# Odd attention layer: turning of tiles, attention cases and gate pieces interleaved over differently shared PSUM banks

## What was changed

The order string is new: the first two cases stand among the value pieces, five cases have one turning step ahead of their reciprocals and one behind them, and the last case stands with the last half piece of the gate. ScalarE's attention step is split at `R` as well, ahead of the diagonals. A case's first bank comes from banks 0, 2 and 4 in turn and its second from 1 and 3 in turn; gate pieces use bank 5 alone, value and q/k pieces still alternate between 4 and 5. Waits follow from that: the scores wait for the copy of the case two before, the gating waits for its gate piece, and the values' output is waited for where it is first read.

```diff
@@ attend_pe
+                    if name == "oo" and t >= 2:
+                        e.wait_ge(*on("weights by key", name, t - 2, 1))
                     for at, n, qs, keys, _, _ in case.parts:
...
+                    if name == "oo" and t == 2:
+                        e.wait_ge(*on("out", li["ov", 3], 1))
                     for hh in range(2):
                         e.wait_ge(*on("weights by key", name, t - 2, hh))
@@ attend_dve
+                    if name == "oo":
+                        e.wait_ge(*on("out", li["og", (t - 2) // 2]))
                     stt(e, case.out, o, 0.5, case.gate, MUL, MUL).then_inc(*up("V", "attended", name, t - 2))
@@ attend_act
                 if t < len(cases):
+                    if name == "oo":
+                        yield
                     for hh in range(2):
                         e.wait_ge(*on("one over sum", name, t, hh))
@@ odd layer
-        o_slots = [(B[0], B[1]), (B[2], B[3]), (B[6], B[7])]
...
-            return Case([("turned", "odd", 15 if hp == 2 else 2 * hp + 1), ("out", li["ov", 3], 1)], o_slots[hp % 3],
+            after = [("turned", "odd", 2 * hp + 1)]
+            if hp == 2:
+                after.append(("out", li["ov", 3], 0))
+            return Case(after, ((B[0], B[2], B[4])[hp % 3], (B[1], B[3])[hp % 2]),
...
-        ODD = "." * 16 + ".QQ" * 8 + "Q" + ".AR" * 8 + "AOAOOO"
+        ODD = "." * 16 + ".QQ.Q.QQ.AR.QQ.AR...." + "AQRQ." * 5 + "AR." + "AOAOOO"
...
+        def odd_bank(u):
+            return B[5] if ODDP[u][0] == "og" else B[4 + u % 2]
+
         def odd_free(u):
-            name, j = ODDP[u]
-            return ("out", li[name, j], u % 2) if name == "ov" else ("out", li[name, j])
+            name, j = ODDP[u - 1 if ODDP[u][0] == "og" else u - 2]
+            return ("out", li[name, j], 1 if ODDP[u][0] == "og" else u % 2) if name == "ov" else ("out", li[name, j])
@@ oddp_pe (and the same bank in oddp_act and oddp_dve)
-                p, b = li[name, j], B[4 + u % 2]
+                p, b = li[name, j], odd_bank(u)
                 if u >= 2:
-                    e.wait_ge(*on(*odd_free(u - 2)))
+                    e.wait_ge(*on(*odd_free(u)))
@@ odd_act
-            walk(ODD, bulk=oddp_act(e), A=attend_act(e, "oo", o_cases, o_z), O=out_act(e, "oo", 8))
+            walk(ODD, reciprocals=True, bulk=oddp_act(e), A=attend_act(e, "oo", o_cases, o_z), O=out_act(e, "oo", 8))
```

## The computation

```python
def moba_layer(x, norm_w, w_in, q_norm, k_norm, w_out, pos):
    h = rms_norm(x, norm_w)
    proj = jnp.einsum("bsd,df->bsf", h, w_in)
    q, k, v, g = split_cols(proj, (MOBA_WIDTH,) * 4)          # 4 x 1024
    q = partial_rope(rms_norm(q.reshape(Bsz, S, 16, 64), q_norm), pos)
    k = partial_rope(rms_norm(k.reshape(Bsz, S, 16, 64), k_norm), pos)
    v = v.reshape(Bsz, S, 16, 64)
    o = moba_attention(q, k, v).reshape(Bsz, S, 1024) * jax.nn.silu(g)
    return x + jnp.einsum("bsf,fd->bsd", o, w_out)
```

## Baseline

| what | value |
|---|---|
| median of 3 runs | 2069.17 us (2066.06 to 2069.47) |
| the profiled execution's own time | 2067.1 us |
| its span in the profile | 2065.1 us |
| granted TensorE clock, mean | 0.969 |
| TensorE matmul busy | 1926.7 us, 93% |
| VectorE busy | 1298.2 us, 63% |
| ScalarE busy | 927.6 us, 45% |
| GpSimd busy | 98.3 us, 5% |
| chain that ended last | PE 78%, DVE 13%, ACT 4%, issue 3% |

### One profiled run, no edit

The page is one execution under the profiler, slowest core; times in us unless marked ns, Lnnn a source line. Parts: engine busy times, 40 slices in busy tenths (PEclk is TensorE's granted clock), DMA queues, the critical chain, the costliest instruction groups (busy, mean ns, idle before and its releaser), DMA issues.

```text
span 2065.1 us, 33768 instructions
## 1 busy us (share of the span) xinstructions
PE 1926.7 (93%) x14411; PEld 1766.6 (86%) x14411; DVE 1298.2 (63%) x1840; ACT 927.6 (45%) x1109; POOL 98.3 (5%) x76
## 2 busy tenths in 40 slices
PE   7899998999889999989999999999899999879777
PEld 7789998999888899978788888888799888779666
DVE  4974666555579547565454658888694567743653
ACT  4453344344344424344344446777565442524253
POOL 0000000000000000000101011111100001000200
PEclk9999999999899999989999999999899999989998
DMA  7321355555432224455555669999999655034310
GB/s 270 103 83 57 103 188 165 184 184 184 128 123 88 67 77 153 135 194 170 166 168 169 195 202 328 328 330 336 228 165 166 109 92 165 14 111 143 102 42 21
DMA packets 234965, 321.80 MB, mean 156 GB/s; under 512 B 6209, under 2 KB 173377, under 8 KB 234561
## 3 DMA queue, kind: packets, MB, share of 16 engines
q1 hardware_dynamic: 234064, 317.76, 51.1%
q10 hardware_dynamic: 752, 1.90, 0.3%
HBM read 317.01 MB, written 1.05 MB: 154 GB/s over the span
## 4 chain that ended last, share of the span: by engine, by line
PE 78%; DVE 13%; ACT 4%; issue 3%; DMA 1%; SPq 0%; DVEq 0%; ACTq 0%
PE b L363 77%; DVE s_arena L379 5%; DVE s_ring_lo L457 3%; ACT s_wh L388 2%; ACT s_arena L388 1%; DMA s_ring<-even_w_in 1%; DVE s_roots L379 1%; DVE s_arena L2172 1%; PE b L1841 1%; DVE s_arena L1310 0%; DVE s_arena L382 0%; DVE s_roots L401 0%; DMA s_ring<-w_in 0%; DVE s_roots L382 0%; DVE s_arena L2100 0%
## 5 line engine op out<-in xcount | busy, mean ns | idle before, releaser
L457 DVE TENSOR_TENSOR s_ring_lo<-s_ring,s_wh 128x2048 fp32r<-128x2048 f32 (+2 forms) x312 | 661.2, 2122 | 411.9 <-ACT s_wh L388 411.1
L388 ACT ACTIVATE s_wh<-s_ring 128x2048 fp32r<-128x2048 f32 (+1 forms) x328 | 574.2, 1752 | 271.0 <-PE b L363 266.6
L363 PE MATMUL b<-s_Hh,s_wh 128*128 128x256 f32 x1832 | 538.3, 294 | 13.9 <-DVE s_Hl L541 12.2
L363 PE MATMUL b<-s_Hl,s_wh 128*128 128x256 f32 x1832 | 524.6, 286 | 0.0
L363 PE MATMUL b<-s_Hh,s_ring_lo 128*128 128x256 f32 x1832 | 524.0, 286 | 0.0
L363 PEld LDWEIGHTS b<-s_Hh,s_wh 128*128 128x128 f32 x1832 | 357.9, 195 | 26.0 <-DVE s_Hl L541 13.5
L363 PEld LDWEIGHTS b<-s_Hl,s_wh 128*128 128x128 f32 x1832 | 358.0, 195 | 0.4
L363 PEld LDWEIGHTS b<-s_Hh,s_ring_lo 128*128 128x128 f32 x1832 | 357.6, 195 | 0.0
L363 PE MATMUL b<-s_wh,s_arena_r 128*128 128x512 f32 (+1 forms) x964 | 305.3, 388 | 3.2 <-DVE s_arena_r L2019 2.6
L363 PE MATMUL b<-s_arena_r,s_wh 128*128 128x256 f32 x1184 | 221.0, 287 | 14.0 <-ACT s_arena_r L388 5.9
L363 PE MATMUL b<-s_arena 64*64 64x64 f32 (+7 forms) x2440 | 203.7, 264 | 26.9 <-ACT s_arena L388 14.2
(11 more groups left out here) (178 smaller groups left out, 1854.5 us busy)
## 6 DMA issues: line engine op xcount, KB each, us to landing
s_ring<-moe_w SPq DMA_DIRECT2D x96, 1024.0 KB, 5.2
s_ring<-moe_w SPq DMA_DIRECT2D x48, 768.0 KB, 4.5
s_ring<-ffn_w SPq DMA_DIRECT2D x33, 1024.0 KB, 5.1
s_ring<-w_gate SPq DMA_DIRECT2D x32, 1024.0 KB, 5.0
s_ring<-even_w_in SPq DMA_DIRECT2D x32, 1024.0 KB, 12.1
s_ring<-w_in SPq DMA_DIRECT2D x26, 1024.0 KB, 5.1
s_ring<-odd_w_in SPq DMA_DIRECT2D x16, 1024.0 KB, 5.2
s_ring<-w_out SPq DMA_DIRECT2D x8, 1024.0 KB, 6.2
```

Source lines behind the costliest of these rows:

```text
L363: return e.matmul(out, l, r, start=start, stop=True, skip_group_check=True)
L388: return e.activation(out, x, ACT.Copy, scale=scale)
L457: e.tensor_tensor(lo, raw_of(i), hi.bitcast(F), SUB).then_inc(*up(engine, "lo", i))
```

## Measured

Change in run time: -0.43%.

| what | before | after |
|---|---|---|
| median of 7 runs | 2067.26 us (2064.58 to 2069.47) | 2057.62 us (2055.37 to 2063.49) |
| ratio of the times | | 0.9957, 95% interval 0.9944 to 0.9971 |
| profiled execution, own time and span | 2067.1 and 2065.1 us | 2063.49 and 2061.7 us |
| granted TensorE clock, mean of the span | 0.969 | 0.965 |
| TensorE matmul and VectorE busy | 1926.7 and 1298.2 us | 1933.1 and 1297.8 us |

The kernel became faster by 0.43% (the medians differ by 9.6 us). The profiled execution of the changed kernel reached the odd layer's factors later (1916.14 instead of 1911.22 us) although nothing ahead of them is changed, so the spans themselves understate the gain, and stages are compared here, not spans.

A forecast was written before the change was run, and what follows sets the result against it. No engine was taken as full: chains of hand-overs left TensorE idle 26.5 of 117.81 us. Opening 7, early part 44, mixed periods 49 and tail 8 + 6, with overlap, gave about 108, hence 2059 us, range 2053 to 2066.

The forecast's parts named there:

- the sum: Odd layer, first attention factors to output projection: opening, early part, mixed periods and tail, about 108 us for 117.81.
- a mixed period takes 9.8 us, five times 49: Five periods, each with a case, a pair of turning steps and half a piece: 9.8 us each, 49 together.
- TensorE's need of 9.3: TensorE work in one mixed period: half piece 2.96, pair of turned tiles 1.6, case 4.7 us.
- the stretch falls from 117.81 to about 108 by overlap at the seams: Turning tiles and attending cases together, 117.81 us, was to take about 108, a gain of 10.
- an opening of 7: The opening factors of the odd layer's stretch, put at 7 us.
- The 44: Ahead of the mixed periods: ten half pieces, three pairs of turning steps and two cases, 44 us.
- The tail: Behind the mixed periods: the last mixed piece and the tail, 8 + 6 us.
- the 6 us taken off: Overlap at the seams between the parts, allowed for in reaching about 108 us.
- the projection behind stays at 28.95: The part behind turning and cases, 28.95 us before, was to keep its time.
- The early cases, counted as filling waits: Two cases started among the value pieces, each adding 4.7 us of TensorE work to fill the other chain's waits.
- the rival of the prediction: Strict engine order and shared banks make chains add: 11.4 us a mixed period, about 2068 us; no separate chance given.
- for the attention copies: TensorE's waits of 7.8 us in the odd layer's stretch, read as waits for the attention copies.

## Looking back

### Why the prediction was right, and where its steps missed

The kernel takes 2057.62 us for 2067.26 (ratio 0.9957, 0.9944 to 0.9971). Forecast were 2059 us and a gain of 10, from waits of two chains filled with each other's work. The direction and the cause hold. The size came out partly by luck: terms of the sum that were too large and too small cancelled, and one part of the change was credited with a use that it doesn't have.

**The main cause: the turning steps now stand where TensorE waits less for them.** In the stage from the odd layer's factors to the first addition to the residual TensorE's busy time hardly changed (118.90 and 117.98 us), and the stage fell from 145.39 to 137.28. Before, 17 turning steps stood two by two between half pieces of the projection. From the first turning matmul to the first case that took 46.03 us at full granted clock. Eight half pieces are 8 x 2.96 = 23.7 of it (2.96 us is 24 matmuls at the 54.26 us that 440 took in the q and k pieces), so sixteen steps and the first scores (about 0.9) cost 22.3 us, 1.3 a step. TensorE itself needs about (9.17/2 - 2.96)/2 = 0.8 us a step: a pair of steps with a half piece took 5.86 us, and TensorE was busy for 9.17 in two of those. Each pair was a round of VectorE, TensorE, VectorE, TensorE that one half piece could not cover.

With the new banks and waits but the old order the kernel took 2065.35 us beside 2065.42, so the gain needs the order. With five mixed periods (a case, a step, the reciprocals, a step, a half piece), nearly all other steps placed singly between half pieces and no early case, it took 2057.39 us beside 2065.42, ratio 0.996, which is the whole gain. There the single steps ahead of the cases left TensorE no wait (25.39 of 25.39 us busy, seven half pieces and 4.7 us for six steps and the first scores), and the other ten steps made the rest of the stage 5.4 us longer, beside the 2.96 of the half piece that moved there: together 10.1 us for 22.3.

The Trainium skill's "Perfetto Trace Analysis", section "Optimization Strategy", says that interleaving may help where a kernel has regimes with different most-contended engines. Here TensorE is the busiest engine in both stretches of before (42.02 of 51.78 us and 47.96 of 59.57), and interleaving them paid all the same. The early cases below show that it does not pay at every place.

**The step "a mixed period takes 9.8 us, five times 49" came out at 50.17, with periods that cost more than it says.** From case to case the five starts lie 7.9, 11.7, 9.4, 11.7 and 9.4 us apart. Only two of the five hold a rounding of weights. A period with one and a period without take 11.7 + 9.4 = 21.1 us, 10.6 each, against 8.5 for a period without turning: a pair of steps costs 2.1 us there, where the sum had 9.8 - 8.5 = 1.3. TensorE's need of 9.3 was not the limit: it was busy for 41.73 of the 50.17 us. The chain of waits of the changed kernel through one of the long periods shows what was (start us, us, what):

```profile
1982.19 1.81 ACT s_wh L388
1984.02 0.52 DVE s_ring_lo L457
1984.54 1.69 issue
1986.23 0.68 DVE s_arena L379
```

ScalarE's rounding of the next weights, and the rest that VectorE takes of it, a single instruction of 2.29 us from 1984.02 on, stand ahead of VectorE's next reading of scores, as they did before the change.

**The step "the stretch falls from 117.81 to about 108 by overlap at the seams" has the right number and the wrong terms.** Marked in both kernels where the last 20 matmuls of the attention start, the stretch went from 117.81 to 107.03 us, with the same 685 matmuls. The terms were an opening of 7, then 44, then 49, then 14, less 6 for an overlap that no row showed. Measured are 6.9, 44.8, 50.2 and 5.2. The 44 counts ten half pieces, of which the first lies in the opening already; for the nine that remain it would be 41, and 3.8 us more were measured, where an early case holds TensorE for 5.2 us. The tail was taken 8.8 us too long. That the 6 us taken off met these errors is luck.

**The step "the projection behind stays at 28.95" was wrong.** From those 20 matmuls on the stage grew to 31.38 us. The last gate piece's second half now stands behind the last case, and after the 20 matmuls TensorE stands 3.6 us until VectorE has taken the rest of rounded weights and scaled that gate piece. The whole stage went from 145.39 to 137.28; its 8.1 us lie near the 0.43% of the times.

**The early cases, counted as filling waits, fill none where the change puts them.** The sum counted two cases among the value pieces at the price of their TensorE work. With early cases but no mixed periods, the kernel was slower than before, 2076.16 us beside 2065.42, and the stage took 156.16 us. In the changed kernel the stretch from case 0 to case 1 took 16.43 us with TensorE busy for 11.22. Behind the case, VectorE has to take the rest of the weights, waits 2.80 us for ScalarE, which rounds them only after the case's diagonals, and scales the next key tile after that; TensorE stands for 5.2 us. With the two turning steps moved ahead of that half piece, the stretch took 11.97 us, and the kernel 2053.98 us for 2058.79 on the same chip. So the rival of the prediction, that the strict order makes the chains add, is real around the early cases. In each mixed period it would have cost 11.4 us; a balanced pair of those took 10.6 each, between the forecast and the rival.

**The waits read as "for the attention copies" were for the scaled diagonals,** which ScalarE writes in the same line L388; nothing in the sum hangs on it.

**The place of a step within the case counts for less than the rest of the order.** With both turning steps behind the reciprocals the five periods took 53.12 us for 50.17 and the kernel 2061.9 us beside 2065.42 of before, about half of the gain. ScalarE's attention step is now split at the reciprocals too; by the code this moves nothing, as no turning step stands in ScalarE's order. That was not run by itself.

**What stays open.** Without the early cases the stage was 133.10 us in its one profile, 12.3 less than before and 4.2 less than in the changed kernel, but the ratios to the kernel before are the same, 0.996 (0.9946 to 0.9974) and 0.9957 (0.9944 to 0.9971), and 12.3 us is more than that first interval allows (5 to 11 us). Whether leaving them out is worth more than nothing can't be said from these runs. How the gain divides between single steps and mixed periods was not run apart either; the split above is read from one trace. Neither is needed for the main cause.

### What to carry to other kernels

Two chains of hand-overs are worth interleaving when a step of one stands in a wait of the other, and the pay is read as the price that a step adds to a period of otherwise the same content (here 2.1 us for a pair of turning steps inside a case, which took 5.86 - 2.96 = 2.9 us beyond its half piece when it stood between half pieces), not as the idle time of the busiest engine. Single steps spread one to a half piece can be cheaper still: six of them cost 3.8 us. In strictly ordered engines look for what a small instruction has been put behind: a 0.48 us scaling behind a long rounding and its rest held TensorE for 5.2 us, and exchanging the two made the median 4.8 us and the stage 3.5 us shorter. When a sum of terms does not give the total that one hopes for, the difference is no "overlap" until a row shows it. Stretches are compared between marks that enclose the same work, and the count of matmuls in the row tells whether they do.

### What the runs showed of the hardware

The price of TensorE's wait did not end with the wait. The stretches of the changed kernel around the stand of 5.2 us, with the granted clock as the third number from the end:

```profile
1936.06:1940.00 3.94, 3.94 (x34) 3.52 (x34) 2.85 (x10) 2.21 (x10) 0.00 (x0) 1.00 0.84 266
1940.00:1945.50 5.50, 0.29 (x2) 0.00 (x1) 2.74 (x3) 3.00 (x6) 0.00 (x0) 0.89 0.00 0
1945.50:1948.00 2.50, 2.50 (x9) 2.32 (x10) 2.29 (x5) 0.00 (x0) 1.46 (x2) 0.50 0.02 7
1948.00:1950.00 2.00, 2.00 (x12) 2.00 (x11) 0.00 (x0) 0.00 (x0) 0.00 (x0) 0.50 0.00 0
```

After the idle stretch the granted clock was 0.50, the lower of its two levels (1.2 GHz of 2.4), in both rows of work, 4.5 us together. The chain of waits shows 34 matmuls, in both places a turning step, a half piece and what follows it up to a case's scores, behind no long wait and behind that one:

```profile
1931.59 4.45 PE b L363 x34
...
1945.50 6.97 PE b L363 x34
```

They took 6.97 us instead of 4.45, 2.5 us on top of the 5.2 of the stand. The mixed periods pay the like, less: there 34 matmuls took 5.93 us behind a wait of 3.9, at a mean clock of 0.71, in this row:

```profile
1990.89:1996.84 5.95, 5.95 (x35) 5.43 (x36) 2.41 (x7) 2.27 (x8) 1.46 (x2) 0.71 0.00 0
```

That the clock has just two levels agrees with the Trainium skill's "TensorE: Matmul & The Clock Gate", section "Part 1: The HAM clock gate", which names 4 of 8 pulses when idle and 8 of 8 when busy; means between, such as 0.79 for the stretch from case 0 to case 1, are stretches that hold both.
